# Row-tiled attention scores: the matmuls of two steps issued next to each other

## The edit

The scores of an even step and of the odd step after it are issued one after the other at the even step; the odd step then has only its transposes, values and fill. The mask matmuls stay with the step that they belong to.

```diff
@@ sweep_pe
+            def scores(s):
+
+                half_array = s < steps and (A.item(2 * s)[1].less or not A.item(2 * s)[1].causal)
+                if not half_array:
+                    score(s)
+                elif s % 2 == 0:
+                    score(s)
+                    score(s + 1)
+
             for s in range(steps + 3) if lag == 2 else ():
-                score(s)
+                scores(s)
                 turn_w(2 * s - 4)
                 turn_w(2 * s - 3)
@@ stick_pe
             turn_in(48 + 10)
             for s in range(STEPS + 2):
-                score(s)
+                if s % 2 == 0:
+                    score(s)
+                    score(s + 1)
                 if s % 4 == 2:
                     values(s // 4 - 1)
                 turn_w(2 * s - 4)
```

## The computation

```python
def memory_attention(q, k, v):
    s = jnp.einsum('bshd,bmhd->bhsm', q, k,
                   preferred_element_type=jnp.float32) * (MEM_DIM ** -0.5)
    p = jax.nn.softmax(s, axis=-1)
    return jnp.einsum('bhsm,bmhd->bshd', p.astype(v.dtype), v)

def causal_block_attention(q, k, v, scale, log_f_cum=None):
    ...
        s = jnp.einsum('bqhd,bkhd->bhqk', q_i, k,
                       preferred_element_type=jnp.float32) * scale
        if log_f_cum is not None:
            s = s + (args[2][..., None].astype(jnp.float32) - f_t[:, :, None, :].astype(jnp.float32))
        ...
        s = jnp.where(mask, s, -jnp.inf)
        p = jax.nn.softmax(s, axis=-1)
...
def stick_breaking(q, k, v):
    ...
        logits = jnp.einsum('bqhd,bkhd->bhqk', q[:, q0:kend], k[:, :kend]).astype(jnp.float32) * scale
        ...
        log_fail = jnp.where(mask, jax.nn.log_sigmoid(-logits), 0.0)
        between = lax.cumsum(log_fail, axis=3, reverse=True) - log_fail
        w = jnp.where(mask, jnp.exp(jax.nn.log_sigmoid(logits) + between), 0.0)
        outs.append(jnp.einsum('bhqk,bkhd->bqhd', w.astype(v.dtype), v[:, :kend]))
```

## The kernel as it stood

| | |
|---|---|
| median of 3 runs | 1190.45 us (1190.24 to 1194.21) |
| span of the profiled execution | 1192.2 us |
| TensorE matmul (PE) busy | 1168.5 us, 98% |
| ScalarE (ACT), VectorE (DVE), GpSimd (POOL) busy | 604.2, 538.3, 432.1 us |
| share of PE in the chain that ended last | 85% |
| half-array scores, stick-breaking (L2031), first to last start | 825.0 to 972.1 us |
| half-array scores, FoX (L878), first to last start | 408.4 to 517.1 us |

### Profiler output for the unedited kernel

One profiled execution on the slowest core, in us unless ns is written; L12 is line 12 of the kernel. 1 busy time (PEld: TensorE's weight loads), 2 busy tenths in 40 slices (PEclk: granted clock), 3 DMA queues, 4 the chain that ended last, 5 costly groups with the idle time before them and its releaser, 6 DMA issues.

```text
span 1192.2 us, 16087 instructions
## 1 busy us (share of the span) xinstructions
PE 1168.5 (98%) x6031; PEld 916.8 (77%) x6031; DVE 538.3 (45%) x987; ACT 604.2 (51%) x1266; POOL 432.1 (36%) x267
## 2 busy tenths in 40 slices
PE   8999999899999999999999999999999999999998
PEld 7988866578988666668888987787666677888886
DVE  4311575636110654454476646502777750033333
ACT  7354677756343654564544654534655552343142
POOL 6534721133344221314343322444222224444451
PEclk9999999999999999999999999999999999999999
DMA  8533211122337999702332312233221113232321
GB/s 300 142 106 69 65 24 47 54 68 81 102 96 65 93 61 95 122 28 82 101 90 58 115 63 66 77 90 105 67 58 54 54 53 90 88 105 90 103 92 70
DMA packets 111549, 100.96 MB, mean 85 GB/s; under 512 B 21157, under 2 KB 98289, under 8 KB 111473
## 3 DMA queue, kind: packets, MB, share of 16 engines
q1 hardware_dynamic: 108928, 95.35, 34.3%
q0 software_dynamic: 864, 3.15, 0.7%
q10 hardware_dynamic: 1680, 1.44, 0.5%
HBM read 94.68 MB, written 2.10 MB: 81 GB/s over the span
## 4 chain that ended last, share of the span: by engine, by line
PE 85%; DMA 6%; DVE 3%; ACT 3%; issue 2%; POOL 1%; SPq 0%; DVEq 0%; ACTq 0%
PE bank L607 49%; PE bank L2015 8%; PE bank L1708 7%; DMA w_raw<-in_w_in_b 6%; PE bank L1500 2%; PE bank L912 2%; PE bank L2031 2%; PE bank L896 2%; PE bank L878 2%; PE bank L2046 2%; PE bank L2058 2%; PE bank L1296 1%; PE bank L1797 1%; DMA w_raw<-in_w_mem_kv 1%; PE bank L717 1%
## 5 line engine op out<-in xcount | busy, mean ns | idle before, releaser
L526 POOL TENSOR_TENSOR w_lo<-w_raw,w_hi 128x1024 fp32r<-128x1024 f32 (+4 forms) x157 | 354.7, 2260 | 685.6 <-ACT w_hi L511 685.6
L511 ACT ACTIVATE w_hi<-w_raw 128x1024 fp32r<-128x1024 f32 (+6 forms) x161 | 159.2, 989 | 234.1 <-PE bank L607 202.8
L607 PE MATMUL bank<-acts_hi,w_hi 128*128 128x512 f32 (+1 forms) x576 | 224.0, 389 | 0.9 <-POOL w_lo L526 0.9
L607 PE MATMUL bank<-acts_lo,w_hi 128*128 128x512 f32 (+1 forms) x576 | 222.6, 386 | 0.0
L607 PE MATMUL bank<-acts_hi,w_lo 128*128 128x512 f32 (+1 forms) x576 | 222.5, 386 | 0.0
L607 PEld LDWEIGHTS bank<-acts_hi,w_hi 128*128 128x128 f32 x576 | 108.2, 188 | 24.3 <-POOL w_lo L526 1.4
L607 PEld LDWEIGHTS bank<-acts_lo,w_hi 128*128 128x128 f32 x576 | 108.2, 188 | 22.0
L607 PEld LDWEIGHTS bank<-acts_hi,w_lo 128*128 128x128 f32 x576 | 108.2, 188 | 21.4
L2152 DVE TENSOR_TENSOR_SCAN arena_end<-arena 128x512 f32<-128x512 f32 (+3 forms) x64 | 83.8, 1309 | 60.0 <-ACT arena L2103 60.0
L607 PE MATMUL bank<-w_hi,acts_hi 128*128 128x512 f32 (+4 forms) x240 | 86.9, 362 | 0.1
L607 PE MATMUL bank<-w_hi,acts_lo 128*128 128x512 f32 (+4 forms) x240 | 86.2, 359 | 0.0
(11 more groups left out here) (307 smaller groups left out, 2122.7 us busy)
## 6 DMA issues: line engine op xcount, KB each, us to landing
w_raw<-in_w_in SPq DMA_DIRECT2D x64, 512.0 KB, 3.6
w_raw<-in_w_out SPq DMA_DIRECT2D x24, 512.0 KB, 3.6
w_raw<-in_w_in_b SPq DMA_DIRECT2D x22, 512.0 KB, 5.1
w_raw<-in_w_in_a SPq DMA_DIRECT2D x10, 512.0 KB, 4.1
w_raw<-in_w_mem_kv SPq DMA_DIRECT2D x8, 512.0 KB, 8.3
w_raw<-in_w_sb_proj SPq DMA_DIRECT2D x8, 512.0 KB, 3.4
w_raw<-in_w_ssd_proj SPq DMA_DIRECT2D x8, 512.0 KB, 3.4
arena_shared<-junk SPq DMA_DIRECT2D x11, 256.0 KB, 20.6
```

The lines of the kernel that those rows point to most:

```text
L511: nc.scalar.activation(w_at(p)[0][:, 0:size], w_raw[p % RAW][:, 0:size], ACT.Copy).then_inc(w_high.sem, 1)
L526: nc.gpsimd.tensor_tensor(lo[:, 0:size], w_raw[p % RAW][:, 0:size], hi[:, 0:size].bitcast(F32), ALU.subtract).then_inc(w_rest.sem, 1)
L607: mm = nc.tensor.matmul(bank_of(S, s, g)[0:lhs.shape[1], 0:rhs.shape[1]], lhs, rhs, start=j + kk + t == 0, stop=j == len(S.pieces) - 1 and ...
```

## On the chip

Run time went up by 1.2%.

The changed kernel takes 1206.34 us (1206.16 to 1206.76, 4 runs) against 1192.07 us (1190.24 to 1194.21, 4 runs) for the kernel before beside it: ratio 1.0125, 95% interval 1.0111 to 1.0140, some 14 us slower. The times of the kernel before lie in two groups, two near 1190.3 and two near 1194 us here, and 10 from 1190.1 to 1190.9 and 11 from 1192.7 to 1194.5 in later runs; so the loss is 16 us against the lower group and 12.5 us against the upper one. The profiled execution has a span of 1205.0 us against 1192.2 us, and the latter is one of the upper group. Three views of the changed kernel follow, each with what to read in it.

A forecast was written before the change was run, and what follows sets the result against it. The prediction took TensorE to bound the kernel where the change acts. From 1190.45 us it subtracted 1.6 for merged memory pairs and added 1.6 for stick-breaking waits and 0.5 for one memory pair: about 1191 us, range 1186.5 to 1197.

The forecast's parts named there:

- TensorE sets the pace there, so only what shortens its stream or makes it wait counts: Stick-breaking stretch: TensorE is busy 147.86 of 148 us at full clock, so only a shorter stream or added waits count.
- In the causal sweeps the switches into half-array work stay as many, and are worth nothing: FoX and stick-breaking, 56 of 72 steps: mask matmuls still separate the scores, so no saving from switches of about 0.09 us.
- The eight memory pairs merge truly and save 0.2 us each: Memory sweeps, which have no mask: 8 pairs merge, each saving 0.2 us of switching, 1.6 us less in all.
- one memory pair of the second layer loses another 0.5 us: Memory sweep of the second layer: one pair may lose another 0.5 us.
- The odd step, which lasted from 877.03 to 880.42, reaches the next pair at about 879.6 once its own 0.75 us of scores is gone: Stick-breaking odd step: without its scores TensorE arrives at about 879.6, before the sigmoids end at 879.77, waiting about 0.2 us.
- The four score banks, no longer a double buffer, make the next pair wait 0.2 us in eight steps, at worst 0.4 us in each of 28: Before score pairs: 0.2 us wait in 8 stick-breaking odd steps, 1.6 us; at worst 0.4 us in all 28 causal pairs.
- that rival: All 28 causal pairs wait 0.4 us for ScalarE or VectorE, about 1202 us; slower by over 0.5% had chance 0.15.

## Review

### Why the prediction was wrong

**The main cause of the outcome.** The kernel became some 14 us slower because the scores of the odd step had stood between the end of one projection and the start of the next, which uses the same PSUM bank. ScalarE needs time to copy the bank out: from the start of the last projection matmul to the first one of the next, 1.17 us at the least. Before the change the odd step's scores, masks and transposes took 1.22 us between the two and hid that; after it only two or four transposes are left, and TensorE idles. Compared with the same two places before, the first projection matmul comes later by 0.79 us in one odd step (0.94 us behind the start of its two transposes instead of 0.15) and by 0.57 us in the other (0.94 us behind the start of four transposes, 893.06 to 894.00, instead of 0.37, 886.10 to 886.47). That is 1.36 us in four steps; four steps took 20.82 us instead of 19.49, 1.33 us more. Seven such periods, with 14 waits, make 9.3 to 9.5 us; a fifteenth wait, 0.4 us near the end, is for a ScalarE sigmoid that empties the same bank. The stage grew by 9.9 us, so little is left for another cause in it.

Three runs make this more than a reading. With the copy cut to 64 of its 512 columns the changed kernel took 1196.8 us, and the same cut did nothing in the kernel before (1191.9 against 1192.7 us; stick-breaking stage 164.1 against 164.4 us). With the scores in pairs as well, but each pair at the odd step, where the scores of two steps cover the copy, the kernel took 1193.9 us and its stick-breaking stage 164.3 us.

The Trainium skill, page "PSUM — Partial Sum Buffer", section "Summary: rules for kernel authors", says that while a matmul runs, data in PSUM should be read from a different bank (or at least a different quadrant), with a semaphore guarding each bank. The trace agrees with what that means here: the next projection does not start before the copy of bank 0 is over, 0.74 us after the copy began.

**The step: TensorE sets the pace there, so only what shortens its stream or makes it wait counts.** Right: in 148 us of the stick-breaking stage it was busy for 147.86 us before and for 141.25 us after, and the time grew by its idle time.

**The step: In the causal sweeps the switches into half-array work stay as many, and are worth nothing.** Right. A score block came 0.09 us later behind a projection matmul than another projection matmul would, and behind a mask matmul it comes 0.10 us later than a transpose does (0.22 us after the two mask matmuls begin, 909.26 to 909.48, against 0.12 before, 877.66 to 877.78). With the pairs at the odd steps, four steps took 19.53 us against 19.49 in the kernel before.

The Trainium skill, page "TensorEngine Tiling (Array Packing)", section "Tiling Modes", says that changing the tiling mode, not just the tile, drains the engine. The trace agrees in kind, with about 0.1 us a switch. By that rule a change that keeps the mask matmuls between the scores saves no switch, which is what four steps at 19.53 us show.

**The step: The eight memory pairs merge truly and save 0.2 us each.** The size was right, the number was not. The matmuls of two memory steps in one run took 1.07 us to the next start (402.49 to 403.56 after the change), two runs of one step each 0.63 us each (401.61 to 402.24 before), which is 0.19 us less a pair. But seven pairs merged and not eight: the first two memory steps of the second layer stood next to each other in the kernel before already (one row of both at 384.07). It is 1.3 us and was lost beside the rest.

**The step: one memory pair of the second layer loses another 0.5 us.** Right, and nearly in size: the pair at 389.75 took 1.44 us to the next start (391.19) instead of 1.07, with a wait for ScalarE before the weight load of its second step.

**The step: The odd step, which lasted from 877.03 to 880.42, reaches the next pair at about 879.6 once its own 0.75 us of scores is gone.** This is the step that failed. It is the time of the odd step that it had wrong: it took the step to be shorter by all that was moved out of it. It was 3.38 us long after the change (904.82 to 908.20), 3.39 before. The cost of TensorE's wait for this copy, 9.9 us in stick-breaking alone, is no term of the sum at all. The prediction saw that ScalarE's copy starts at 877.13, and followed the chain only forward to the sigmoids; it did not ask who else waits for that copy. The kernel's code for the projection says it in one line: the first matmul of a projection waits for the copy of the one before. In the trace before no wait was to be seen, because it was covered, with 0.05 us to spare (1.22 less 1.17).

**The step: The four score banks, no longer a double buffer, make the next pair wait 0.2 us in eight steps, at worst 0.4 us in each of 28.** This did not happen in the stick-breaking stage: the sigmoids ended at 907.66 and the pair started at 908.20, and the list of waits has no score line of that stage. The time of that rival, about 1202 us, was not far from the measured one, but this was luck: the loss came by another mechanism, at another instruction. Behind the last FoX projection one score wait of this kind appeared, for VectorE, of 0.9 us.

**Why FoX lost less than stick-breaking.** FoX has ten of the waits for the copy, and loses 1.33 us in four steps as well (427.35 to 446.93 before, 19.58 us; 429.18 to 450.09 after, 20.91 us), so some 6.7 us were to be lost in five periods, but the stage grew by 2.0 us only, from 121.2 to 123.2. The profiled execution of the kernel before had its own loss there, which the changed one did not have. PE's timeline of the kernel before, and under it ACT's:

```profile
476.55 0.28 PE L885 MATMUL bank<-later_keys,ident_b 128*128 128x128 bf16 x2
479.03 1.10 PE L896 MATMUL bank<-ident,arena 128*128 128x128 f32 x8 [2.19 <-ACT arena L963]
479.82 0.31 PE L896 MATMUL bank<-ident,arena 128*128 128x128 f32 x1
480.06 3.98 PE L912 MATMUL bank<-arena 128*64 128x512 f32 x16
```

```profile
476.79 1.06 ACT L511 ACTIVATE w_hi<-w_raw 128x1024 fp32r<-128x1024 f32 x1 [3.77 <-DMA w_raw<-in_w_in_b]
477.75 0.39 ACT L952 ACTIVATE arena<-arena,stat 128x128 f32<-128x128 f32 x1
```

ScalarE waited 3.77 us for a weight piece, TensorE 2.19 us for ScalarE, and behind that idle time the granted clock, a mean of the levels 1.2 and 2.4 GHz, was 0.58 of full speed in the window from 480 to 484 us, so that the 16 value matmuls took 3.98 us and not 2.37. With the 0.54 us of an earlier wait that is 4.3 us; 6.7 less 4.3 is 2.4, near the 2.0 measured. The kernel whose FoX stage is as before, with pairs in stick-breaking only, had it too in its profiled execution: ScalarE waited 2.69 and 3.81 us for pieces, TensorE 2.23 us for ScalarE, and the granted clock was 0.57 from 481 to 485 us. In the changed kernel ScalarE waited for no piece in this stage. The kernel before may have this loss in some executions only: its times lie in two groups some 3 us apart, and the profiled execution is of the upper one. That fits, but no execution of the lower group was profiled. That the changed kernel is spared because it asks for the pieces later is argued, not shown: no run changed the time of the loads.

### What to carry to other kernels

Before work is moved out of a slot on the busiest engine, look at what stands to the left and the right of it and which buffer the two share. Filler can be the cover of another engine's latency, and a list of waits shows nothing of it, since the wait is covered. Here the time between the last matmul into a bank and the first one into it again was to be compared with the copy between them, before the scores in it were touched. If a grouping is wanted, put it where the cover is needed: pairs at the even steps cost 14 us, pairs at the odd ones 1 us by the medians (3 us against the lower group of times of the kernel before). Even there one pair, in the memory steps of the second layer, had lost its cover: it waited 2.57 us for ScalarE, where 16 projection matmuls had stood before.

### What the runs showed of the hardware

Two float32 half-array score matmuls on different halves of the array overlapped: in the changed kernel their four passes of 512 columns took 1.06 us to the next start (908.20 to 909.26), while the full-array scores of the MLA stage, in the kernel before, took 1.72 us for as many passes (159.01 to 160.73), both at full clock. A copy by ScalarE of 128x512 out of PSUM took 0.60 us, of 128x64 0.22 us, so an eighth of the columns was still more than a third of the time. One late weight piece cost TensorE more than its wait: 2.19 us idle, and then 1.6 us by the lower clock (3.98 less 2.37 us). The clock fell in the same way behind the 2.57 us wait of the kernel with pairs at the odd steps (0.50 from 390 to 392 us), and stayed at 1.00 over a wait of 0.78 us in the changed kernel (833 to 837 us).
